# A decoder layer whose router moves into the output projection, with logits from unnormalised sums

## The chip, the cores and the metric

The kernel runs on one core of one Trainium2 chip. The metric is the device time of a run in microseconds. The program is written for the engines by hand: TensorE (PE, with its weight loads as PEld), VectorE (DVE), ScalarE (ACT), GpSimd (POOL) and SyncE (SP) each have their own list of instructions, and meet by semaphores.

## The reference, cut to what matters

One layer handles 1088 tokens of 1024 features: 1024 of a prompt and 64 of eight decoded sequences. After attention and retention, which the change leaves alone, the rest of the layer is this:

```
h      = x + mix @ w_out                           # output projection and residual
u      = h * rsqrt(mean(h*h) + eps) * ln2_g
g      = softmax(u @ w_group)                      # 4 groups, the best one is kept
el     = (u @ w_expert)[best group]                # 8 experts of it, the best two are kept
weight = g[best] * softmax(el)[two best] / their sum
y      = sum over the two experts e of weight_e * (silu(u @ w_gate[e]) * (u @ w_up[e])) @ w_down[e]
out    = h + y
```

There are 32 experts, each with two matrices of 1024 x 256 and one of 256 x 1024. 1088 tokens with two experts each make 2176 (token, expert) pairs.

## The kernel before

The program is a row of stages. Each is a block in which every engine runs its own list; a stage ends when all lists have ended, and its semaphores are freed before the next one begins (L67 to L80).

- First stage, `first_norm_and_index` (L96): the first norm and the indexer's projection. SP's list also writes zeros over the unused rows of the DRAM tensor `y_rows` (L142 to L145) and waits for them; POOL stores the indexer's keys (L274).
- Attention and retention stages follow; they are not touched.
- `output_projection` (L1592): nine tiles of tokens, eight of 128 and a last one, the sample tile, of 64. For each tile PE multiplies the mixed heads by `w_out` in two halves (L1649; the sample tile in one go, L1640), DVE adds x into `h` (L1720), ACT and DVE find 1/rms (L1697 to L1725), DVE writes `xn = h / rms` with its features permuted (L1726), PE turns `xn` (eight transposes, L1660), DVE takes the turned tile with `ln2_g` multiplied in (`take_turned`, L1708), and PE makes 36 logits a token (L1669). PE's order is written by hand: between the halves of tile i it turns tile i-1, behind them it makes the logits of tile i-1 (L1673 to L1687). POOL stores h and xn to DRAM. SP loads the weights of the first four experts meanwhile.
- `route` (L1742): all nine tiles at once. DVE picks group and experts in some 70 linked steps (each waits for the step before it, by `Chain`, L83), PE counts how many tokens before each one chose the same expert (its rank, L1783 to L1797), DVE turns this into a row of the experts' table (`pos`), POOL scatters token numbers into a list in DRAM with 18 indirect DMAs (L1820), and SP reads the list back (L1779).
- `experts` (L1906): an expert has a slot of 96 rows; four slots are a round of three units of 128 rows. Eight rounds hold the 32 experts; further rounds for tokens beyond 96 of an expert (overflow) run only if there are any, by a count read at run time (L1942 to L1950). For unit n PE runs the gate and up product G(n) (L2041), turns the rows of unit n+1 (L2010), runs the down product of unit n-1 (L2026) and turns h of unit n (L2049). POOL's list gathers the rows of `xn` by token number (L1977 to L1983), unit n+3 as soon as unit n is turned. ACT takes y of a unit from PSUM and stores 128 rows to `y_rows` (L2064 to L2066). SP loads weights into the four slots as they come free.
- `combine` (L2113): for every tile POOL gathers two rows of `y_rows` a token (L2138), DVE adds them with their weights to h (L2147, L2151), SP stores the sum (L2128).

POOL's list is in order: its copy of 128 token numbers, a wait, and the indirect DMA are

```
nc.gpsimd.tensor_copy(ids[:, v:v + 1], M["token"][:, column]).then_inc(ids_ready, 1)
pool.wait_ge(ids_ready, n + 1)
pool.sem_inc(gathers, 1)
pool.indirect_dma_start(xg[:, v, :], None, S["xn"], bass.IndirectOffsetOnAxis(ap=ids[:, v:v + 1], axis=0)
```

In the run shown no expert has more than 96 tokens: the weights of 32 experts are loaded and 24 units are computed.

## Time and profile before

| | |
|---|---|
| median of three runs | 1546.89 us (1546.77 to 1551.08) |
| the profiled execution | 1550.25 us, of which the span from first to last instruction is 1548.2 us |
| mean granted TensorE clock | 0.936 |
| busy | PE 1339.8 us (87%), PEld 693.3, DVE 752.9 (49%), ACT 495.3, POOL 162.1 |
| output projection | 985.9 to 1142.0 us |
| router | 1142.0 to 1191.6 us |
| experts | 1191.6 to 1503.5 us |
| combine | 1503.5 to 1548.2 us |

The span is one execution on the chip, in microseconds from its first instruction. Engines are busy when they execute, not when they wait or issue a DMA from SP or ACT. A matmul's weights are loaded by PEld beside PE's work.

Columns of the views below. Busy time by stretch: start and end, length, busy us and instructions of PE, PEld, DVE, ACT and POOL, the granted TensorE clock, the busy share of the DMA engines, GB/s. Timeline: start, duration, engine (SPq is SP's queue), line, operation, output <- inputs; in brackets the idle time before it and what ended it. Waits: who waited for whom, total us, times, longest. Costliest groups: count, then busy us and mean ns of one, then idle us before it and what ended it. DMA issues: the last number is the median us from issue to landing.

### The profile page before, as it was taken

To read this page: it belongs to the slowest core of one execution; us is meant where nothing else is said; L and a number is where in the kernel's file an instruction comes from. 1 tells how busy PE (TensorE), PEld (TensorE's weight loads), DVE (VectorE), ACT (ScalarE), POOL (GpSimd) and SP (SyncE) were. 2 spreads that over 40 slices of the span, in tenths; PEclk is the share of its full clock that TensorE was granted. 3 is DMA by queue.
4 is the path that set the end of the run, shared out by engine and by line. 5 is a ranking of instruction groups with operands and counts; after the bars stand their busy time and mean duration, and the time that the engine had idled before them with its cause. 6 is when DMAs were issued, how large, how long until landed. Compare 5 with 4: busy or idle time off the path is not lost. (4 is left out here: it accounts for less than half of the span.)

```text
span 1548.2 us, 23208 instructions
## 1 busy us (share of the span) xinstructions
PE 1339.8 (87%) x8813; PEld 693.3 (45%) x8827; DVE 752.9 (49%) x1908; ACT 495.3 (32%) x945; POOL 162.1 (10%) x211
## 2 busy tenths in 40 slices
PE   7799899999998999799959999799930999999960
PEld 5534355455554444366536766355520333333320
DVE  3244365886876889577746656022251111111115
ACT  3244235535556752266633332010000111111110
POOL 0110000000000000000033331000005100110014
PEclk9999999999999999899979999699965999999995
DMA  7955030001130000300039999476211799999968
GB/s 190 331 175 153 8 75 1 1 4 25 61 112 16 28 27 14 136 1 2 2 93 404 418 418 415 149 279 250 75 42 34 265 417 423 422 422 422 422 258 318
DMA packets 88025, 282.78 MB, mean 183 GB/s; under 512 B 35768, under 2 KB 37464, under 8 KB 67288
## 3 DMA queue, kind: packets, MB, share of 16 engines
q1 hardware_dynamic: 62272, 160.67, 28.4%
q0 software_dynamic: 21168, 107.01, 18.1%
q10 hardware_dynamic: 4496, 13.91, 2.2%
q8 instruction: 56, 0.92, 0.2%
q14 instruction: 33, 0.27, 0.1%
HBM read 240.03 MB, written 46.65 MB: 185 GB/s over the span
## 5 line engine op out<-in xcount | busy, mean ns | idle before, releaser
L687 PE MATMUL x_psZ<-w,uT 128*128 128x512 f32 (+1 forms) x960 | 365.6, 562 | 6.6 <-PEq L73 6.6
L687 PEld LDWEIGHTS x_psZ<-w,uT 128*128 128x128 f32 (+1 forms) x960 | 159.3, 184 | 185.5 <-issue 179.5
L2041 PE MATMUL e_psG<-e_wgu,e_xT 128*32 128x512 f32 x1536 | 171.2, 598 | 8.0 <-DMA e_wgu<-in_w_up 6.4
L2106 DVE TENSOR_TENSOR e_h<-e_gate,e_psG 128x256 f32<-128x256 f32 x24 | 14.7, 612 | 248.9 <-ACT e_gate L2073 248.9
L1649 PE MATMUL o_ps<-o_w,k_mixT 128*128 128x512 f32 x256 | 114.8, 603 | 6.7 <-DMA o_w<-in_w_out 6.7
L1145 DVE TENSOR_SCALAR_CACHE_REDUCE x_junk<-sc,x_mid 128x384 bf16<-128x384 f32 (+3 forms) x128 | 109.2, 909 | 1.1
L2041 PEld LDWEIGHTS e_psG<-e_wgu,e_xT 128*32 128x32 f32 x1536 | 48.7, 110 | 113.5 <-issue 113.5
L2026 PE MATMUL e_psY<-e_wd,e_hT 128*32 128x512 f32 x768 | 87.4, 595 | 1.8 <-ACT e_hT L2079 1.8
L1401 PE MATMUL s_psK<-k_identity,s_ring 128*128 128x128 f32 x512 | 65.4, 283 | 18.6 <-DMA s_ring<-in_cache_k,k_quarter_id 18.5
L401 PE MATMUL x_psG<-uT,k_mixT 128*128 128x384 f32 (+1 forms) x192 | 72.6, 497 | 7.7 <-PEq L73 7.7
L1649 PEld LDWEIGHTS o_ps<-o_w,k_mixT 128*128 128x128 f32 x256 | 48.2, 193 | 63.0 <-issue 54.2
L1128 ACT ACTIVATE mask_s<-sc_s,x_nmid 64x2112 bf16<-64x2112 f32 x32 | 65.7, 2052 | 21.4 <-DVE x_nmid L1141 21.2
L1401 PEld LDWEIGHTS s_psK<-k_identity,s_ring 128*128 128x128 f32 x512 | 59.0, 146 | 25.1 <-DMA s_ring<-in_cache_k,k_quarter_id 23.6
L1480 ACT ACTIVATE s_kcT<-s_psK 128x512 f32<-128x512 f32 x64 | 37.3, 593 | 98.1 <-PE s_psK L1401 98.1
L2010 PE MATMUL e_psX<-k_identity,e_xg 128*128 128x128 f32 x200 | 28.2, 286 | 43.7 <-DMA e_xg<-xn_rows,e_ids 43.7
L1128 ACT ACTIVATE mask_s<-sc,x_nmid 128x1024 bf16<-128x1024 f32 x64 | 59.8, 935 | 2.1
L670 POOL DMA_DIRECT2D out<-x_nat x9 | 4.9, 549 | 521.6 <-DVE x_nat L1019 521.6
L1697 ACT ACTIVATE o_xn<-o_h 128x1024 f32<-128x1024 f32 (+1 forms) x9 | 9.5, 1057 | 151.8 <-DVE o_h L1720 151.8
L1282 ACT ACTIVATE w<-a_psT 128x512 f32<-128x512 f32 (+3 forms) x96 | 43.3, 486 | 42.8 <-PE a_psT L1232 42.6
L2064 ACT ACTIVATE e_y<-e_psY 128x1024 f32<-128x1024 f32 x24 | 24.6, 1023 | 100.8 <-PE e_psY L2026 100.8
L2073 ACT ACTIVATE e_gate<-e_psG 128x256 f32<-128x256 f32 x24 | 9.2, 384 | 147.6 <-PE e_psG L2041 147.6
L1512 DVE COPY s_kcT<-s_psK 128x512 f32<-128x512 f32 x64 | 43.4, 689 | 24.7 <-PE s_psK L1401 24.7
(327 smaller groups left out, 1978.7 us busy)
## 6 DMA issues: line engine op xcount, KB each, us to landing
e_wgu<-in_w_gate SPq DMA_DIRECT2D x32, 1024.0 KB, 13.4
e_wgu<-in_w_up SPq DMA_DIRECT2D x32, 1024.0 KB, 15.6
e_wd<-in_w_down SPq DMA_DIRECT2D x32, 1024.0 KB, 12.8
w<-in_w_in SPq DMA_DIRECT2D x6, 2048.0 KB, 9.4
y_rows<-e_y ACTq DMA_DIRECT2D x24, 512.0 KB, 8.1
y_rows<-n_blank SPq DMA_DIRECT2D x18, 512.0 KB, 14.5
skew<-bias_rows SPq DMA_DIRECT2D x8, 576.0 KB
n_x<-in_x_prompt SPq DMA_DIRECT2D x8, 512.0 KB, 4.2
```

The lines of the kernel that those rows point to most:

```text
L401: mm = nc.tensor.matmul(psG[q % 2][:, :width(t)], w[:, k, b * P:(b + 1) * P], A["uT"][:, k, t * P:t * P + width(t)], start=(k == 0), stop= ...
L687: mm = nc.tensor.matmul(psZ[u % 2][rows, :of.stop - of.start], A["uT"][:, k, cols_of(i)], w[:, c, k, of], start=(k == 0), stop=(k == KD - ...
L1128: nc.scalar.activation(junk_act[:n, :view(i).shape[1]], view(i), ACT.Sign, bias=nmid[:n, i:i + 1], accum_out=count[:n, i:i + 1]).then_inc( ...
L1145: nc.vector.tensor_scalar(junk[:, junk_at[j]:junk_at[j + 1]], view(i), mid[:, i:i + 1], None, ALU.is_ge, ALU.add, accum_out=count[:, i:i + ...
L1282: nc.scalar.activation(probT[:, u % 2, hh, b0:b0 + nb, :], psT[:, t % 2, :nb, :], ACT.Copy).then_inc(t_taken, 1)
L1401: mm = nc.tensor.transpose(psK[:, pr, r * P:(r + 1) * P], ring[:, slot, r, pair(pr)], A["identity"][:, :])
L1480: nc.scalar.activation(kcT[:, c % 2, pr, :], psK[:, pr, :], ACT.Copy).then_inc(k_taken[0], 1)
L1512: nc.vector.tensor_copy(kcT[:, c % 2, pr, :], psK[:, pr, :]).then_inc(k_taken[1], 1)
L1649: mm = nc.tensor.matmul(ps[:n, i % 2, half * 512:(half + 1) * 512], A["mix"](i)[:, k, :], w[:, k, half * 512:(half + 1) * 512], start=(k = ...
L2010: mm = nc.tensor.transpose(psX[:, half, k, :], xg[:, slot, (4 * half + k) * P:(4 * half + k + 1) * P], A["identity"][:, :])
L2026: mm = nc.tensor.matmul(psY[strip(s), c * 512:(c + 1) * 512], hT[:, slot, f, strip(s)], wd[:, slot_of(slot, s), f, c * 512:(c + 1) * 512], ...
L2041: mm = nc.tensor.matmul(psG[strip(s), v, :].rearrange("p (c f) -> p c f", c=2), xT[:, v, k, strip(s)], wgu[:, slot_of(v, s), :, k, :], sta ...
```

## The change

1. `route` and the zeros of the first stage are gone.
2. PE turns `h` itself, read at a step of eight features, as soon as the sums are there; the logits are scaled by 1/rms when DVE takes them from PSUM. `xn` is still written and stored.
3. In the output projection DVE routes each tile: `choose` (group and experts, 24 linked steps) one tile behind, `find_places` (11 linked steps) two tiles behind. PE counts ranks tile by tile (`rank`) and builds the list of places by a product of two one-hot matrices (`enter`), so the list needs no DRAM unless there is overflow.
4. The overflow's list (24 slots) is made inside the experts' second round: POOL issues 2 x 9 indirect DMAs, whose indices are all out of range where nothing overflows, reads 2304 numbers back and takes two steps on them, all in its list between scatters and gathers. DVE's part (`count_slots`, `place_overflow`, `weigh`) runs in the first round.
5. Unused rows of a slot have an index out of range, so that gathers and stores skip them; `xg` is set to zero once. y is stored by POOL, scattered to the row of its (choice, token). In POOL's list unit n's gather is followed by the scatter of unit n-3, which waits for ACT's copy.
6. `combine` loads y in order, by plain DMAs from SP and ACT into 18 buffers, and stores from both.

The diff, cut:

```diff
-            sp.wait_ge(blank_ready, 1)
-            for r in range(NE * CAP, SLOTS * CAP, P):
-                sp.dma_start(S["y"][r:r + P, :], blank[:, :]).then_inc(cleared, 16)
-            sp.wait_ge(cleared, 16 * (SLOTS - NE) * CAP // P)
...
             def turn(i):
                 n = rows_of(i)
-                pe.wait_ge(xn_ready, i + 1)
+                pe.wait_ge(h_ready, i + 1)
...
-                    mm = nc.tensor.transpose(psT[:, k, :n], xn[:n, i % 2, k * P:(k + 1) * P], A["identity"][:n, :n])
+                    mm = nc.tensor.transpose(psT[:, k, :n], h[:n, i % 2, :].rearrange("t (p k) -> t k p", k=KD)[:, k, :], A["identity"][:n, :n])
...
+            def rank(i, logits_before):
+                n = rows_of(i)
+                pe.wait_ge(both_ready, i + 1)
+                pe.wait_ge(lg_taken, logits_before)
...
+                nc.tensor.matmul(rank_ps(i), A["above_b"][:n, :n], both[:n, i % 2, :], start=True, stop=False, skip_group_check=True)
+                nc.tensor.matmul(rank_ps(i), A["ones_b"][:, :n], before[:, i % 3, :], start=False, stop=True, skip_group_check=True
+            def enter(i):
+                n = rows_of(i)
+                pe.wait_ge(placed, i + 1)
+                for c in range(2):
+                    mm = nc.tensor.matmul(R["list_ps"][:, :NU], at_place[:n, i % 2, c, :], of_unit[:n, i % 2, c, :],
...
                 if i == NT:
-                    project_sample()
+                    project_sample(range(6))
                     turn(i - 1)
+                    rank(i - 2, i - 1)
+                    project_sample(range(6, KD))
                 else:
                     project_half(i, 0)
                     if i:
                         turn(i - 1)
+                    if i >= 2:
+                        rank(i - 2, i - 1)
                     project_half(i, 1)
                 if i:
                     logits(i - 1)
+                if i >= 3:
+                    enter(i - 3)
             turn(NT)
             logits(NT)
+            rank(NT - 1, TILES)
+            enter(NT - 2)
+            rank(NT, TILES)
+            enter(NT - 1)
+            total()
+            enter(NT)
...
+                V.tensor_scalar(lg, lg_ps[:n, i * NR:(i + 1) * NR], rstd[:n, i:i + 1], None, ALU.mult).then_inc(lg_taken, 1)
...
             for i in range(TILES):
                 n = rows_of(i)
                 if i:
                     take_turned(i - 1)
+                if i >= 2 and i < NT:
+                    find_places(i - 2)
                 dve.wait_ge(y_ready, i + 1)
...
                 ins.then_inc(h_ready, 1)
+                if i == NT:
+                    find_places(NT - 2)
                 dve.wait_ge(squared, i + 1)
...
+                if 0 < i < NT:
+                    choose(i - 1)
             take_turned(NT)
+            choose(NT - 1)
+            choose(NT)
+            find_places(NT - 1)
+            find_places(NT)
...
-def route(nc, S, A, M, ps):
...
-def experts(nc, S, A, M, E):
+def experts(nc, S, A, M, E, R):
...
-                pool.indirect_dma_start(xg[:, v, :], None, S["xn"], bass.IndirectOffsetOnAxis(ap=ids[:, v:v + 1], axis=0)
-                                        ).then_inc(x_loaded[v], 16)
+                pool.indirect_dma_start(xg[:, v, :], None, S["xn"], bass.IndirectOffsetOnAxis(ap=ids[:, v:v + 1], axis=0),
+                                        bounds_check=TOK - 1, oob_is_err=False).then_inc(x_loaded[v], 16)
+            def scatter(v, column, n):
+                pool.wait_ge(y_taken, n + 1)
+                nc.gpsimd.tensor_copy(rows[:, v:v + 1], M["place"][:, column]).then_inc(rows_ready, 1)
+                pool.wait_ge(rows_ready, n + 1)
+                pool.sem_inc(scatters, 1)
+                pool.indirect_dma_start(S["y"], bass.IndirectOffsetOnAxis(ap=rows[:, v:v + 1], axis=0), y[:, v, :], None,
+                                        bounds_check=2 * TOK - 1, oob_is_err=False).then_inc(y_stored[v], 16)
...
                 gather(v, bass.ds(n, 1), n)
+                if not (isinstance(it, int) and it == 0):
+                    scatter(v, bass.ds(n - UNITS, 1), n - UNITS)
+            def overflow(it, v):
+                if it == 1 and v >= 1:
+                    c = v - 1
+                    pool.wait_ge(tok_ready, c + 1)
+                    pool.wait_ge(pos_ready, c + 1)
+                    for i in range(TILES):
+                        m, q = rows_of(i), c * TILES + i
+                        if q >= 6:
+                            pool.wait_ge(listed[q % 6], 16 * (q // 6))
+                        pool.indirect_dma_start(S["token_list"], bass.IndirectOffsetOnAxis(ap=M["pos"][:m, c, i:i + 1], axis=0),
+                                                tok[:m, c, i:i + 1], None, bounds_check=MORE * CAP - 1, oob_is_err=False).then_inc(listed[q % 6], 16)
+                    if c == 1:
+                        for j in range(6):
+                            pool.wait_ge(listed[j], 16 * (2 * TILES // 6))
...
+                            pool.dma_start(M["place"][:, NU:], S["token_list"].rearrange("(s c) o -> c (s o)", c=P)).then_inc(read, 16)
+                        pool.wait_ge(read, 16)
...
+            last = rounds(pool, body, unrolled=2, between=overflow)
...
-                act.wait_ge(y_taken, n + 1)
-                act.dma_start(S["y"][bass.ds(n * P, P), :], y[:, slot, :]).then_inc(y_stored[slot], 16)
...
+            for v in range(UNITS):
+                V.memset(xg[:, v, :], 0.0).then_inc(blank, 1)
             take_tokens(0, 0)
-            rounds(dve, body)
+            rounds(dve, body, between=lambda it, v: (count_slots, place_overflow, weigh)[v]())
...
+        load = lambda engine, c, i: engine.dma_start(y[:rows_of(i), c, i, :], S["y"][c * TOK + i * P:c * TOK + i * P + rows_of(i), :]
...
             for i in range(TILES):
+                load(sp, 0, i)
+            for i in range(0, TILES, 2):
                 sp.wait_ge(ready, i + 1)
```

The steps of `choose` up to `both` (what `rank` waits for) are one copy of the logits, three times four to find the first largest value, four to pick out the experts' logits and strike out the first choice, and three to write the choices: 19 with the first; five more follow.

## Rows read from the trace of the kernel before

**Rows 1.** Busy time by stage: router, experts, combine.

```profile
1142.00:1191.60 49.60, 2.31 (x54) 2.06 (x54) 21.91 (x74) 1.73 (x3) 18.87 (x21) 0.50 0.07 1
1191.60:1503.50 311.90, 291.27 (x2552) 98.23 (x2552) 42.79 (x74) 44.24 (x73) 28.73 (x50) 0.98 0.93 379
1503.50:1548.20 44.70, 0.00 (x0) 0.00 (x0) 23.04 (x18) 0.00 (x0) 20.50 (x18) 0.50 0.84 300
```

**Rows 2.** Timeline of a tile of the output projection.

```profile
1046.83 1.04 PE L1660 MATMUL o_psT<-k_identity,o_xn 128*128 128x128 f32 x8
...
1054.78 1.22 DVE L1720 TENSOR_TENSOR o_h<-o_ps,o_x 128x1024 f32<-128x1024 f32 x1 [5.64 <-PE o_ps L1649]
...
1056.28 7.11 PE L1649 MATMUL o_ps<-o_w,k_mixT 128*128 128x512 f32 x16
...
1057.84 1.34 DVE L1726 TENSOR_SCALAR o_xn<-o_h,o_rstd 128x1024 f32<-128x1024 f32 x1
...
1063.23 1.04 PE L1660 MATMUL o_psT<-k_identity,o_xn 128*128 128x128 f32 x8
```

**Rows 3.** Who waited for whom on SP's queue.

```profile
SPq L101 <- DMA y_rows<-n_blank: 13.6, 1, 13.6
```

**Rows 4.** Timeline of the end of the first stage.

```profile
61.98 0.95 POOL L274 DMA_DIRECT2D out<-nat  x1 [2.31 <-DVE wi L212]
...
69.75 1.28 ACT L476 ACT_TABLE_LOAD   x1 [7.18 <-PEq L73]
```

**Rows 5.** POOL's stores of the first stage, issue to landing.

```profile
DMA to landing us min/median/max: 1.7/5.5/6.3
```

**Rows 6.** Timeline from the sample tile through the router to the experts' first gather.

```profile
1121.96 7.09 PE L1640 MATMUL o_ps<-o_w,k_mixT 128*64 128x512 f32 x32
...
1159.43 0.17 DVE L1888 TENSOR_TENSOR g_s<-g_s 128x9 f32<-128x9 f32 x1
1159.63 0.17 DVE L1889 TENSOR_TENSOR g_s<-g_s 128x9 f32<-128x9 f32 x1
...
1185.70 0.38 SPq L1779 DMA_DIRECT2D m_token<-token_list  x1
1191.62 0.18 POOL L1979 COPY e_ids<-m_token 128x1 uint32<-128x1 uint32 x1 [7.13 <-POOLq L73]
...
1192.64 1.01 POOL L1982 DMA_INDIRECT e_xg<-xn_rows,e_ids  x1 [0.84 <-POOL e_ids L1979]
```

**Rows 7.** DMA issues of the router; last column: median us to landing.

```profile
token_list<-g_tok,m_pos POOLq DMA_INDIRECT x18, 2.2
...
m_token<-token_list SPq DMA_DIRECT2D x1, 21.0 KB, 5.0
```

**Rows 8.** Costliest groups from 1010 to 1548 us.

```profile
L1820 POOL DMA_INDIRECT token_list<-g_tok,m_pos x18 | 18.0, 1001 | 23.3 <-DVE m_pos L1892 18.1 <-issue 5.2
...
L1726 DVE TENSOR_SCALAR o_xn<-o_h,o_rstd 128x1024 f32<-128x1024 f32 (+1 forms) x9 | 12.2, 1351 | 0.3
...
L2147 DVE SCALAR_TENSOR_TENSOR k_mixT<-c_ya,m_weight,k_mixT 128x1024 f32<-128x1024 f32 x8 | 10.3, 1285 | 24.6 <-DMA c_ya<-y_rows,m_pos 24.6
```

**Rows 9.** Timeline of the experts: G(0), G(2), ACT's copy of y(1).

```profile
1199.73 8.50 PE L2041 MATMUL e_psG<-e_wgu,e_xT 128*32 128x512 f32 x64 [0.87 <-DVE e_xT L2097]
...
1222.54 7.08 PE L2041 MATMUL e_psG<-e_wgu,e_xT 128*32 128x512 f32 x64
...
1234.28 1.02 ACT L2064 ACTIVATE e_y<-e_psY 128x1024 f32<-128x1024 f32 x1 [4.21 <-PE e_psY L2026]
```

**Rows 10.** Busy time of one experts' round and of a stretch of combine.

```profile
1282.40:1318.30 35.90, 34.64 (x309) 11.67 (x312) 5.18 (x9) 5.24 (x9) 3.44 (x6) 1.00 1.02 422
1528.00:1536.00 8.00, 0.00 (x0) 0.00 (x0) 5.72 (x5) 0.00 (x0) 1.87 (x2) 0.50 1.03 418
```

**Rows 11.** Who waited for whom in the experts, 1191 to 1504 us.

```profile
PE e_psG L2041 <- DMA e_wgu<-in_w_up: 6.4, 5, 1.3
```

**Rows 12.** The tile of the experts' gathered rows, from issue to landing.

```profile
DMA to landing us min/median/max: 4.2/8.8/10.9
```

More of the change, by code:

```diff
@@ L270, in _ @@
         def _(pool):
-            nc.gpsimd.memset(blank[:, :], 0.0).then_inc(blank_ready, 1)
             for i in range(TILES):
@@ L1636, in _, with project_sample @@
         def _(pe):
-            def project_sample():
-                for k in range(KD):
+            def project_sample(ks):
+                for k in ks:
                     for rows, of in column_groups(NT, D):
@@ new lines, in find_places @@
+            def find_places(i):
+                n = rows_of(i)
+                dve.wait_ge(rank_ready, i + 1)
+                r = R["rank"][:n, :, i]
+                V.tensor_copy(ranks[:n, :], rank_ps(i)).then_inc(rank_taken, 1)
+                dve.wait_ge(rank_taken, i + 1)
+                link(V.tensor_tensor(prod[:n, :, :], R["pick"][:n, :, i, :], ranks[:n, :].unsqueeze(1).to_broadcast([n, 2, NE]), ALU.mult))
+                link(V.tensor_reduce(r, prod[:n, :, :], AX_X, ALU.add))
+                link(V.tensor_tensor(at[:n, :], r, starts[:n, i % 2, :], ALU.add))
+                link(V.scalar_tensor_tensor(value[:n, :], r, float(CAP), row_value[:n, :, i], ALU.is_lt, ALU.mult))
+                link(V.tensor_tensor(past[:n, :, :], unit_ends[:n, :].unsqueeze(1).to_broadcast([n, 2, NU]),
+                                     at[:n, :].unsqueeze(2).to_broadcast([n, 2, NU]), ALU.is_le))
+                link(V.tensor_reduce(unit[:n, :], past[:n, :, :], AX_X, ALU.add))
+                link(V.scalar_tensor_tensor(place[:n, :], unit[:n, :], -float(P), at[:n, :], ALU.mult, ALU.add))
+                if i >= 2:
+                    dve.wait_ge(listed, i - 1)
+                link(V.tensor_tensor(at_place[:n, i % 2, :, :], place_id[:n, :].unsqueeze(1).to_broadcast([n, 2, P]),
+                                     place[:n, :].unsqueeze(2).to_broadcast([n, 2, P]), ALU.is_equal))
+                for c in range(2):
+                    ins = V.tensor_scalar(of_unit[:n, i % 2, c, :], A["expert_id"][:n, :NU], unit[:n, c:c + 1], value[:n, c:c + 1],
+                                          ALU.is_equal, ALU.mult)
+                    if c == 0:
+                        link(ins)
+                ins.then_inc(placed, 1)
+                dve.wait_ge(placed, i + 1)
@@ L1711, in _ @@
+            link(V.memset(before[:, 0, :], 0.0))
+            for name in ("pick", "rank", "group_gap", "second_gap"):
+                link(V.memset(R[name][tuple([slice(None)] * len(R[name].shape))], 0.0))
+            link(V.tensor_scalar(expert_at[:, :], A["expert_id"][:, :], float(CAP), None, ALU.mult))
             for i in range(TILES):
@@ L1924, in experts @@
         xg = sb("xg", [P, UNITS, D])
-        ids = sb("ids", [P, UNITS], U32)
+        ids, rows, second = sb("ids", [P, UNITS], U32), sb("rows", [P, UNITS], U32), sb("second", [P, (SLOTS - NE) * CAP // P], U32)
+        MORE = SLOTS - NE
+        over, more_slots = sb("over", [P, 3, NE]), sb("more_slots", [P, NE, MULTIPLES])
+        extra, ovx, left = sb("extra", [P, MORE, NE]), sb("ovx", [P, MORE]), sb("left", [P, 1])
+        prod, s4 = sb("prod", [P, TILES, NE]), sb("s4", [P, 2, TILES])
+        tok = sb("tok", [P, 2, TILES], U32)
+        totals_ready, pos_ready, tok_ready, read = sem("totals_ready"), sem("pos_ready"), sem("tok_ready"), sem("read")
+        exps_ready, dve_done, second_ready, blank = sem("exps_ready"), sem("dve_done"), sem("second_ready"), sem("blank")
+        listed = [sem(f"listed{j}") for j in range(6)]
         xT = sb("xT", [P, UNITS, KD, P])
@@ L1990, in body @@
                 gather(v, bass.ds(n, 1), n)
-            last = rounds(pool, body)
+                if not (isinstance(it, int) and it == 0):
[14 more added lines that the diff above has]
+                            pool.wait_ge(listed[j], 16 * (2 * TILES // 6))
+                        with nc.allow_non_contiguous_dma(reason="one row id per partition"):
+                            pool.dma_start(M["place"][:, NU:], S["token_list"].rearrange("(s c) o -> c (s o)", c=P)).then_inc(read, 16)
+                        pool.wait_ge(read, 16)
+                        nc.gpsimd.tensor_scalar(second[:, :], M["place"][:, NU:], float(TOK), float(TOK), ALU.is_ge, ALU.mult).then_inc(second_ready, 1)
+                        pool.wait_ge(second_ready, 1)
+                        nc.gpsimd.tensor_tensor(M["token"][:, NU:], M["place"][:, NU:], second[:, :], ALU.subtract).then_inc(second_ready, 1)
+                        pool.wait_ge(second_ready, 2)
+            for c in range(2):
+                nc.gpsimd.iota(tok[:, c, :], [[P, TILES]], base=c * TOK, channel_multiplier=1).then_inc(tok_ready, 1)
+            last = rounds(pool, body, unrolled=2, between=overflow)
             pool.wait_ge(x_turned, last * UNITS + 1)
@@ L1997, in _ @@
             gather(0, slice(0, 1), last * UNITS + UNITS)
+            for v in range(UNITS):
+                scatter(v, bass.ds(last * UNITS + v, 1), last * UNITS + v)
+            for v in range(UNITS):
+                pool.wait_ge(y_stored[v], last * 16 + 16)
         @block.tensor
@@ new lines, in place_overflow @@
+            def place_overflow():
+                for c in range(2):
+                    link(V.tensor_tensor(prod[:, :, :], R["pick"][:, c, :, :], over[:, 2, :].unsqueeze(1).to_broadcast([P, TILES, NE]), ALU.mult))
+                    link(V.tensor_reduce(s4[:, 0, :], prod[:, :, :], AX_X, ALU.add))
+                    link(V.tensor_scalar(s4[:, 1, :], R["rank"][:, c, :], float(CAP), float(2 * MORE * CAP), ALU.is_lt, ALU.mult))
+                    link(V.tensor_tensor(s4[:, 0, :], s4[:, 0, :], R["rank"][:, c, :], ALU.add))
+                    link(V.tensor_tensor(s4[:, 0, :], s4[:, 0, :], s4[:, 1, :], ALU.add))
+                    V.tensor_copy(M["pos"][:, c, :], s4[:, 0, :]).then_inc(pos_ready, 1)
+                    dve.wait_ge(pos_ready, c + 1)
```

341 lines of the change are left out of this document (153 added, 188 removed).

## The prediction

> **The bound.** I read busy time by stage first [rows 1]. The router takes 49.6 us with TensorE busy 2.31 us and DMA at 1 GB/s: it is one chain of small steps. The experts take 311.9 us, TensorE busy 291.27 and DMA 93%: two limits close together. In combine TensorE rests, DVE has 23.04 us of work in 44.7, DMA is at 84%. Then the timeline of a tile in the output projection [rows 2]: turns start at 1046.83 and 1063.23, a period of 16.40 us, TensorE without a gap, DVE and ACT mostly idle. So work put beside the tiles is free while it fits there; what follows the last tile is not. In the experts, what POOL's queue holds back counts as soon as a gather comes late.
>
> **First stage.** SP waits 13.6 us for 18 transfers of zeros [rows 3], and the next stage starts at 69.75. The latest other work is POOL's store, issued at 61.98 [rows 4], landing 1.7 to 6.3 us later [rows 5]. A stage change costs 0.9: the id list issued at 1185.70 landed 5.0 later, the next operation came at 1191.62 [rows 6, 7]. With landings of 1.7 to 5.5 (the median) the stage ends at 64.6 to 68.4, a gain of 1.4 to 5.1. I take -4.0: the stores compete with the clears, so it is nearer the short landing.
>
> **Projection, TensorE.** New per tile: rank (two matmuls) and enter (two fp32 matmuls, two passes each), six instructions, at 0.13 us as in the turn (8 in 1.04 us [rows 2]). Ahead of the sample tile that is six ranks and five enters, 1.6 + 2.6 = 4.2. The turn now reads h at a step of 8 elements. No row shows such a read on TensorE. A DVE pass that writes 1024 elements at a stride takes 1351 ns, one with all in order 1285 [rows 8], 5% more at 1.3 ns an element, and the turn needs only about 1.0 ns a column. I take 0.2 us a turn, 1.6 for eight; the bounds are 0 and a doubling, 1.04 a turn. Shift of the sample tile: 5.8.
>
> The Trainium skill (SBUF — State Buffer, under Door 1) says that memory lines there are 16 bytes and that an access to a new line each time pays a penalty; h's step is 32 bytes. If that doubled the turns they would cost 9.4 instead of 1.8 in all. No row before decides this; it is rival B.
>
> **Projection, DVE.** choose has 24 linked steps, find_places 11. Small linked steps start 0.20 us apart [rows 6]; the router's mean, with sizes up to 768, is 21.91/74 = 0.30 [rows 1]. The new ones have 1 to 96 elements (one has 256), nearer the first: 0.22, so 5.3 and 2.65 us. The cover: with t0 = 1056.28, the start of a tile on TensorE, xn ends at 1057.84 + 1.34 = t0 + 2.9 [rows 2]; enter delays t0 by 0.5, hence t0 + 2.4. The 19 steps to `both` end at t0 + 6.6, and rank wants it after the turn, t0 + 6.95 + 1.04 = 8.0. The rest of choose, take_turned and find_places end by t0 + 12.0, before the next sums at 15.3. Cost nothing; past 0.29 us a step, TensorE would wait in every tile. DVE's first memsets, three small tables on SP's queue and POOL's clearing of the list come before the first sums, while TensorE works on the first tile: nothing, unless a table delays x of the third tile, which SP asks for only after those sums.
>
> **Stage end.** From the sample tile's start, 6/8 of its 7.09 us [rows 6], turn, rank and the rest put its sums at 8.7. Then DVE is alone: add 1.4, three find_places 8.0, norm 2.1, take_turned 0.7, choose 5.3 + 5.1, total and the last three steps 1.1, waits for TensorE 0.6: 24.3, ending at 33.0. With shift and stage change 5.8 + 33.0 + 0.9 = 39.7, where now 1191.62 - 1121.96 = 69.66 pass [rows 6]: -30.0. About 75 steps lie there; at 0.20 it is -31.5, at 0.30 -24.
>
> **Experts, edges.** At the start the first gather waits for the first memset of xg, 1024 elements, priced as the 1285 ns pass: +1.2. The exponentials lie before the first gate, 8.5 us away [rows 9]. count_slots, place_overflow and weigh (5.1, 3.8, 1.1 us at such prices) fall between DVE's tasks of 12 us apart. Bytes: a round of 35.9 us moves 422 GB/s [rows 10], TensorE waits 6.4 us in all for weights [rows 11]. Gathers and stores shrink from 3072 rows to the 2176 real ones, a round from 15.7 to 14.8 MB, 37.2 to 35.1 us: now under TensorE's 35.9. I take -5 (0 if skipped rows cost as much, -6.4 at best). The last store leaves through POOL, whose copy and pause take 1.0 [rows 6]: +1.0.
>
> **Experts, POOL.** It is passed by 24 scatters, 18 list DMAs and the list's reading, all ahead of later gathers. Count from G(0) = 1199.73; G(2) is at 22.81, a unit takes 11.97 (35.9/3), so G(4) 46.75 and G(5) 58.72. y(1) is in SBUF at 1235.30, 35.6 [rows 9]. A copy, pause and indirect DMA take 2.0 [rows 6]; a list DMA 1.00 and a pause of 5.2/18: 1.29 [rows 8].
> Scatter(1) ends at 37.6, nine list DMAs at 49.2. Gather(5) starts its DMA at 50.2 and lands 4.2 to 10.9 later [rows 12]; turn(5) wants it at G(4) + 7.08 = 53.8, so it may be up to 7 late. Scatter(2) ends at 53.2, nine more list DMAs at 64.8, landed 2.2 later [rows 7], 67.0. Reading the list took 5.0 with idle DMA [rows 7]; now the gate and up weights of two experts (4.2 MB, 10 us at 422 GB/s) are asked for at the end of G(5), just before: 5 to 15, I take 10. Two POOL steps 0.4, copy and pause 1.0, landing 5.5 (the weights are through by then): gather(6) at 84. Turn(6) wants it at G(5) + 7.08 = 65.8. 18 us late on TensorE, gather(5)'s lateness contained. With the shortest terms it is 12, with the longest 28.5, and about none if a DMA with no index in range is nearly free. TensorE then restarts slowly: the first G took 8.50 against 7.08 [rows 9], +1.4. Experts: 1.2 - 5 + 1.0 + 18 + 1.4 = +16.6.
>
> **Combine.** 13.4 MB (two y rows in, one sum out per token) at the 418 GB/s of its best stretch [rows 10] take 32 us, with 5 around them for first and last landing and the stage change: 37 for 44.7, -7.7 (0 to -10). DVE's 23 us lie beneath.
>
> **Sum.** -4.0 - 30.0 + 16.6 - 7.7 = -25.1: span 1548.2 to 1523.1, profiled execution 1550.25 to 1525.2. That execution lies 3.4 above the median of the runs, 1546.89, which so becomes 1522. From no change a measurement here can tell about 0.3%, 4.6 us.
>
> **Rivals.**
> A: list DMAs without an index in range cost POOL little. For: they move nothing. Against: the present ones move 4 bytes an index and still cost 1.29. Then turn(6) is in time: 1522 - 19.4 = 1503.
> B: strided turns at twice the price, 7.6 more than I took: 1530. For: the rule above; against: DVE's 5%.
> C: the list is slower still, since POOL must write 2304 four-byte transfers. Turn(6) comes 28 to 45 late: 1532 to 1549, about 1540. The Trainium skill (DMA: Bandwidth & Descriptors, Queues, rings and completion order) says each DMA engine alternates between queues packet by packet, so small ids would queue behind weight rows. What speaks against the worst: TensorE's own wait dries up the weights.
> D, slower than before: gathers late in every unit, because each now follows a scatter. y(n-3) is in SBUF at G(n-1) + 0.8, scatter 2.0, copy and pause 1.0: gather(n+1) starts at G(n-1) + 3.8 and is wanted at 11.97 + 7.08 = 19.05. It may take 15.2 us; the longest now is 10.9 [rows 12]. Beyond that each us costs about 18 units x 1 us; from 16.9 on the kernel is over 1551.5. For: one queue, full DMA. Against: fewer bytes than now.
>
> **Chances.** Forecast 0.53, A 0.15, B 0.11, C 0.13, D 0.08. Faster: all but D and the upper part of C, 0.87; same 0.05; slower 0.08. The range reaches from A's middle to C's middle, 1502 to 1542, leaving out half of A, part of C and D, about 0.2; the bounds of the step price (+6) and of combine lie within.
>
> **Signs.** Right: no router stage; about 34 us from the sample tile to the next stage; TensorE idle before its turns of the sixth and seventh unit (15 to 20 us together) and nowhere else in the experts, weight waits near zero; combine about 37. Wrong: waits of rank for `both` in each tile, turns over 1.3 us, gathers late after the second round, or POOL's list DMAs well under 1 us.

## The result and the profile after

The kernel before has a median of 1547.43 us (6 runs, 1544.61 to 1551.08), the changed kernel 1535.40 us (6 runs, 1530.36 to 1541.26): a ratio of 0.9918, 95% interval 0.9897 to 0.9940, 12.0 us less. The forecast was 25.1 us less. The sign and the range held; less than half of the gain came.

The profiled execution of the changed kernel took 1532.11 us, its span 1530.2 against 1548.2 before, 18.0 less. Of these, 5.8 lie between the first stage and the output projection, in code that the change doesn't touch: the sampler's stage there took 190.6 us in the profiled execution before, 185.4 in this one, and 183.2 to 189.0 in the profiled executions of the eight kernels below, all of which have it unchanged. The rest, cut at the same places in both traces:

| part of the trace | before, us | after, us | difference | forecast |
|---|---|---|---|---|
| first stage, to the next stage's first operation | 69.75 | 66.15 | -3.6 | -4.0 |
| output projection's start to the sample tile | 136.1 | 139.7 | +3.6 | +5.8 |
| sample tile to POOL's first operation in the experts | 69.7 | 36.0 | -33.7 | -35.8 |
| from there to the first gate matmul, G(0) | 8.1 | 9.4 | +1.3 | +1.2 |
| G(0) to the end of the last copy of y | 299.6 | 319.4 | +19.8 | +14.4 |
| from there to combine's first load | 4.8 | 11.7 | +6.9 | +1.0 |
| combine, from its first load | 44.0 | 37.5 | -6.5 | -7.7 |
| sum | | | -12.2 | -25.1 |

So nearly all that the change was to gain came, and the experts gave back more than was forecast, in two places: between G(0) and the last copy, and behind it.

Busy time by stretch of the changed kernel, to be read beside [rows 1]: the experts, the time between their last copy and combine, combine.

```profile
1152.10:1481.00 328.90, 295.94 (x2552) 99.66 (x2552) 54.48 (x107) 43.30 (x76) 78.34 (x119) 0.94 0.85 336
1481.00:1492.60 11.60, 0.00 (x0) 0.00 (x0) 0.00 (x0) 0.00 (x0) 1.16 (x2) 0.58 0.09 36
1492.60:1530.20 37.60, 0.00 (x0) 0.00 (x0) 22.78 (x18) 0.00 (x0) 0.00 (x0) 0.50 0.93 356
```

TensorE's share and the DMA's share in the experts have both fallen: neither is the bound at every moment any more. In the stretch of 11.6 us all engines rest but for 1.16 us of POOL's last copy and issue, and DMA is at 9%.

TensorE's timeline of a tile in the output projection, beside [rows 2]; then DVE's of the same tile.

```profile
1106.06 1.04 PE L1677 MATMUL o_psT<-k_identity,o_h 128*128 128x128 f32 x8
1106.94 0.18 PE L1701 MATMUL lg_ps<-o_both,k_above_b 128*128 128x32 bf16 x1
...
1106.99 7.11 PE L1666 MATMUL o_ps<-o_w,k_mixT 128*128 128x512 f32 x16
...
1115.65 0.60 PE L1709 MATMUL list_ps<-o_of_unit,o_at_place 128*128 128x24 f32 x4
1116.18 5.37 PE L1656 MATMUL o_ps<-o_w,k_mixT 128*64 128x512 f32 x24
```

```profile
1097.21 1.23 DVE L1849 TENSOR_TENSOR o_h<-o_ps,o_x 128x1024 f32<-128x1024 f32 x1 [2.96 <-PE o_ps L1666]
...
1101.42 0.25 DVE L1782 TENSOR_SCALAR o_lgs<-lg_ps,o_rstd 128x36 f32<-128x36 f32 x1
...
1105.57 0.19 DVE L1795 TENSOR_TENSOR o_both<-r_pick 128x32 bf16<-128x32 f32 x1
...
1114.20 1.23 DVE L1849 TENSOR_TENSOR o_h<-o_ps,o_x 128x1024 f32<-128x1024 f32 x1 [2.96 <-PE o_ps L1666]
```

The period is 1114.20 - 1097.21 = 16.99 us, where it was 16.40: 0.6 for enter, next to nothing for rank. The turn of h at a step of 8 elements takes 1.04 us, as the turn of xn did, and what follows it starts 0.88 us after it (1106.06 to 1106.94), as before (1014.04 to 1014.92). What has become slower is the load of its rows as weights, which PEld does beside the products. First the changed kernel's (ns, shortest, median, longest of 72), then before's:

```profile
L1677 PEld LDWEIGHTS o_psT<-k_identity,o_h x72: 183/189/204, 1004.8 to 1131.2; 128*128 128x128 f32 x64, 64*128 64x128 f32 x8
```

```profile
L1660 PEld LDWEIGHTS o_psT<-k_identity,o_xn x72: 138/141/222, 1013.6 to 1136.5; 128*128 128x128 f32 x64, 64*128 64x128 f32 x8
```

A load takes 189 ns instead of 141, and TensorE does not wait for it. `both` is done at 1105.76, rank starts at 1106.94, behind the turn; DVE still rests 2.96 us ahead of each sum. The steps of the router fit beside the tiles.

TensorE in the experts, at the two places where it stands still (the square bracket at a line's end gives the idle time before it and what ended it):

```profile
1222.83 1.96 PE L2047 MATMUL e_psX<-k_identity,e_xg 128*128 128x128 f32 x8 [7.03 <-DMA e_xg<-xn_rows,e_ids]
1224.72 4.62 PE L2063 MATMUL e_psY<-e_wd,e_hT 128*32 128x512 f32 x32
...
1251.90 1.96 PE L2047 MATMUL e_psX<-k_identity,e_xg 128*128 128x128 f32 x8 [15.19 <-DMA e_xg<-xn_rows,e_ids]
1253.80 5.44 PE L2063 MATMUL e_psY<-e_wd,e_hT 128*32 128x512 f32 x32
...
1266.54 1.09 PE L2047 MATMUL e_psX<-k_identity,e_xg 128*128 128x128 f32 x8
1267.56 3.64 PE L2063 MATMUL e_psY<-e_wd,e_hT 128*32 128x512 f32 x32
```

The turns of the sixth and seventh unit wait 7.03 and 15.19 us for their gathers, 22.2 together. The work right behind takes 1.96 + 4.62 and 1.96 + 5.44 us, where an undisturbed unit has 1.09 + 3.64: 4.5 us more. The granted clock tells why (busy time by stretch; the third number from the end is the clock):

```profile
1203.70:1215.80 12.10, 12.10 (x110) 3.97 (x106) 1.72 (x3) 1.68 (x3) 7.30 (x9) 1.00 0.87 339
...
1222.80:1229.60 6.80, 6.78 (x42) 2.84 (x42) 1.38 (x2) 0.18 (x1) 3.17 (x4) 0.71 0.68 272
...
1251.90:1259.50 7.60, 7.60 (x42) 3.00 (x42) 1.38 (x2) 0.19 (x1) 0.00 (x0) 0.63 0.15 61
```

After a pause TensorE works at first at the lower of its two levels, 1.2 instead of 2.4 GHz (the turn takes nearly twice its 1.09 us): 0.71 and 0.63 of full speed over turn and down product, 1.00 in a unit with no pause. Pauses and slow restart make 26.7 us. The waits for gate and up weights, 6.4 us before [rows 11], are gone from the list of waits: -6.4 + 26.7 = 20.3, about the 19.8 of the table.

POOL's timeline between these turns shows what held the gathers back:

```profile
1209.27 0.98 POOL L2010 DMA_INDIRECT token_list<-e_tok,m_pos  x1 [1.80 <-DMA token_list<-e_tok,m_pos]
...
1227.74 0.98 POOL L2010 DMA_INDIRECT token_list<-e_tok,m_pos  x1 [3.02 <-DMA token_list<-e_tok,m_pos]
...
1230.31 0.92 POOL L2010 DMA_INDIRECT token_list<-e_tok,m_pos  x1 [0.30 <-issue]
1235.10 1.30 POOL L2016 DMA_DIRECT2D m_place<-token_list  x1 [3.87 <-DMA token_list<-e_tok,m_pos]
1240.75 0.31 POOL L2018 TENSOR_SCALAR e_second<-m_place 128x18 uint32<-128x18 uint32 x1 [4.35 <-DMA m_place<-token_list]
...
1243.73 1.15 POOL L1980 DMA_INDIRECT e_xg<-xn_rows,e_ids  x1 [0.92 <-POOL e_ids L1977]
```

The list DMAs cost POOL 0.98 us and a pause of 0.30 each, as before, although no index of theirs is in range here. What is new are the waits for their landings, 1.80, 3.02 and 3.87 us, and the 4.35 for the read.

And the end of the experts (timeline, then two instructions of the stage's `with` line, L1902, under which the end of its block stands; this view also shows what only the sequencers do):

```profile
1479.92 1.02 ACT L2101 ACTIVATE e_y<-e_psY 128x1024 f32<-128x1024 f32 x1 [3.92 <-PE e_psY L2063]
...
1482.14 0.98 POOL L1988 DMA_INDIRECT y_rows<-e_y,e_rows  x1 [0.86 <-POOL e_rows L1985]
1492.66 1.96 SPq L2205 DMA_DIRECT2D c_y<-y_rows  x4
```

```profile
L1902 ACTq DRAIN  x1: 8/8/8, 1485.6 to 1485.6; - x1
L1902 POOLq DRAIN  x1: 5627/5627/5627, 1485.7 to 1485.7; - x1
```

The last scatter is issued by 1483.12 and has landed by 1485.6, when ScalarE, which waits for it, goes on. Then POOL drains for 5.63 us, and only then does the barrier let the other engines go. In the kernel before, POOL drained too:

```profile
L1919 POOLq DRAIN  x1: 10427/10427/10427, 1452.5 to 1452.5; - x1
```

That was over at 1462.9, with 40 us of the experts still to come; ScalarE stored last, and its drain is 8 ns.

### The profile page after: what moved, and what is told of

It reads as the page before. It is cut to its first block and busy times, and to the rows that moved or that the text cites. A ratio compares the mean times of both kernels' runs of the same rounds, so it can differ in the third digit from the quotient of the medians.

```text
span 1530.2 us, 23557 instructions
## 1 busy us (share of the span) xinstructions
PE 1349.0 (88%) x8829; PEld 697.6 (46%) x8829; DVE 807.4 (53%) x2191; ACT 492.8 (32%) x945; POOL 173.2 (11%) x244
## 3 DMA queue, kind: packets, MB, share of 16 engines
q10 hardware_dynamic: 2848, 7.88, 1.4%
```

## The experiments

All eight start from the changed kernel. Where a text says Q, K and so on, these are the theories as named in it. The forecast's own theory was Q: the gathers are late because 18 list DMAs and a read stand ahead of them in POOL's queue.

**No list.** The condition of `overflow` and all beneath it go.

```diff
             def overflow(it, v):
-                if it == 1 and v >= 1:
-                    c = v - 1
...
+                return
```

> The changed kernel without the overflow list in the experts: GpSimd's 18 list DMAs, the reading of the list and the two steps behind it are left out (the part of the routing that serves experts with more than 96 tokens). Numbers of the changed kernel: 319.4 us from the first gate matmul (G(0)) to the last copy of y, in it TensorE idle 7.03 and 15.19 us before its turns of the sixth and seventh unit, and 4.5 us more in the turns and down products right behind these two pauses. Theory Q (those gathers stand behind the list in GpSimd's queue): both pauses go, 26.7 us less, 292.7 from G(0) to the last copy, whole kernel near 1535.4 - 26.7 = 1508.7. Rival K (the gathers are late because the DMA engines are full at this place): the pauses shrink by less than half, 306 us or more remain, 1522 or more. Side question, TensorE's waits for gate and up weights (6.4 us before the change, 0 after): if they went because fewer bytes move, they stay under 1 us here; if they went because the two pauses let the weights run ahead, about 6 us come back and the stretch takes 299, the kernel 1515.

Measured: 1510.49 us (4 runs, 1505.4 to 1512.71), ratio to before 0.9750 (0.9717 to 0.9783), 25 us under the changed kernel. From G(0) to the last copy it is 293.3 us (292.7 expected). Whom TensorE waited for in the experts and the end of the output projection, the first lines (us in total, times, longest):

```profile
PE e_psX L2028 <- DMA e_xg<-xn_rows,e_ids: 9.1, 1, 9.1
PE list_ps L1709 <- DVE o_of_unit L1824: 3.9, 2, 2.2
PE e_psG L2059 <- DVE e_xT L2114: 1.6, 2, 0.9
```

The 9.1 us are the wait for the very first gather. Both pauses are gone and with them the slow restarts: Q holds, K falls. No wait for weights comes back without the pauses either; so the pauses hadn't hidden them. The experts of this kernel are 6.3 us shorter than those of before, which is the 6.4 of [rows 11].

**List read later.** The read moves from behind the 18th list DMA to behind the scatter that follows the seventh unit's gather; its two steps stand a unit later, and POOL's rounds are written out up to there.

```diff
-                    if c == 1:
+                if it == 2 and v == 0:
                     for j in range(6):
                         pool.wait_ge(listed[j], 16 * (2 * TILES // 6))
...
+                if it == 2 and v == 1:
                     pool.wait_ge(read, 16)
...
-            last = rounds(pool, body, unrolled=2, between=overflow)
+            last = rounds(pool, body, unrolled=3, between=overflow)
```

> The changed kernel with the reading of the list moved: asked for after the gather of the seventh unit, its two steps one unit later; the 18 list DMAs stay where they are. Theory Q with the reading as the larger part: the seventh unit's gather starts when GpSimd has issued the last list DMA (1231.2 in the changed kernel's trace, instead of 1243.7), so the pause before its turn falls from 15.19 to 2 to 5 us, the one before the sixth unit's turn stays 7.0; 12 us less in the experts, whole kernel about 1523. Rival I (the issuing of 18 DMAs is what counts, and reading is short): the pause falls by 3 us or less, whole kernel 1532 or more. Rival K (full DMA engines): the pause stays over 10.

Measured: 1520.21 us (4 runs, 1519.65 to 1523.47), ratio 0.9827 (0.9799 to 0.9855); 302.7 us from G(0) to the last copy, 16.6 less than in the changed kernel. TensorE's timeline around the two turns:

```profile
1227.81 1.97 PE L2048 MATMUL e_psX<-k_identity,e_xg 128*128 128x128 f32 x8 [7.88 <-DMA e_xg<-xn_rows,e_ids]
1229.70 5.62 PE L2064 MATMUL e_psY<-e_wd,e_hT 128*32 128x512 f32 x32
...
1242.62 1.09 PE L2048 MATMUL e_psX<-k_identity,e_xg 128*128 128x128 f32 x8
```

The pause before the sixth unit stays (7.88), the one before the seventh is gone altogether, where 2 to 5 us of it were expected: its gather starts at 1237.39, and the first pause has pushed the turn that wants it back to 1242.62. So 16.6 of the 26.7 us go with the read and the wait for it, and some 10 stay with the first nine DMAs; behind their pause, the second nine make none of their own. Q holds with the reading as the larger part; I falls.

**No drain.** One argument.

```diff
-        block = ctx.enter_context(nc.Block())
+        block = ctx.enter_context(nc.Block(no_gpsimd_drain=True))
```

> The changed kernel with the experts' block ended without GpSimd's drain instruction; nothing else. In the changed kernel 11.7 us pass from the end of the last copy of y to combine's first load, and GpSimd's drain of 5.63 us, begun after the last scatter has landed, lies in them. Theory E (the drain is on the path because GpSimd is now the last engine): 11.7 falls to about 6.1, whole kernel about 1530. Rival B (the barrier and the clearing of this stage's semaphores, or the write of the scattered rows, take that time whatever GpSimd does before): 11 to 12 stay, 1535.

Measured: 1528.64 us (4 runs, 1524.88 to 1531.22), ratio 0.9882 (0.9853 to 0.9911). The end of the experts:

```profile
1477.57 1.02 ACT L2101 ACTIVATE e_y<-e_psY 128x1024 f32<-128x1024 f32 x1 [3.92 <-PE e_psY L2063]
...
1484.66 0.32 SPq L2205 DMA_DIRECT2D c_y<-y_rows  x1
```

1484.66 - 1478.59 = 6.07 us where it was 11.72: E to the tenth. The landing of the scatter and the barrier, which B blamed, are in these 6.1. The medians differ by 6.8 us, and the runs of the two kernels overlap by 0.9; the exact figure is that of the trace.

**No wait ahead of the drain.** POOL's last three waits go; ScalarE has the same ones.

```diff
                 scatter(v, bass.ds(last * UNITS + v, 1), last * UNITS + v)
-            for v in range(UNITS):
-                pool.wait_ge(y_stored[v], last * 16 + 16)
```

> The changed kernel with GpSimd's own three waits at the end of the experts left out (ScalarE waits for the same three landings), so that its drain begins when the last scatter is issued and not when it has landed, 2.4 us earlier. If the drain has a length of its own, about 5.6 us: 11.7 us between the last copy of y and combine's first load fall to about 9.3. If it runs until some time after the landing of what GpSimd issued: 11.7 stay. If it only waits for landings and its 5.63 us were something else: 6 to 7. Whole kernel within 0.4% of the changed one in each case.

Measured: 1533.27 us (4 runs, 1528.23 to 1533.88), ratio 0.9897 (0.9866 to 0.9928). From the last copy's end, 1484.35, to combine's first load, 1493.52, it is 9.17 us, as the first case said. The drain, in the same view of L1902:

```profile
L1902 POOLq DRAIN  x1: 6841/6841/6841, 1485.3 to 1485.3; - x1
```

It is entered earlier, at 1485.3, and is over at 1492.1, 5.6 us after the scatter's issue ended at 1486.53. So the time is its own and doesn't depend on the landing here.

**List spread.** The same DMAs, two behind the scatter of each unit, where POOL is idle for 7.8 us.

```diff
-                if it == 1 and v >= 1:
-                    c = v - 1
...
+                n = it * UNITS + v
+                for q in range(2 * (n - 4), 2 * (n - 3)) if 4 <= n < 4 + TILES else ():
+                    c, i = q // TILES, q % TILES
...
+                if n == 4 + TILES:
...
+                if n == 5 + TILES:
...
-            last = rounds(pool, body, unrolled=2, between=overflow)
+            last = rounds(pool, body, unrolled=5, between=overflow)
```

> The changed kernel with the same 18 list DMAs spread out: two behind the scatter of each of nine units (the fifth to the thirteenth unit of GpSimd's queue), the list read one unit later and its two steps a unit after that. Nothing is left out. The kernel without the list has a median of 1510.5 us, GpSimd idle 7.8 us in each unit, no pause of TensorE in the experts. Theory Q (the pauses come from 18 DMAs and a read standing together ahead of two gathers): two list DMAs take 2.6 of these 7.8 us, so no pause over 0.5 us; what is left of the list is a longer drain at the end (5.63 against 4.07 us), whole kernel about 1512. Rival P (each list DMA costs the path something wherever it stands, through the DMA engines or the issue): pauses or weight waits of 0.5 us or more in several of the nine units, 5 us or more in all, 1517 or more.

Measured: 1506.02 us (5 runs, 1504.93 to 1511.12), ratio 0.9734 (0.9718 to 0.9750); 294.6 us from G(0) to the last copy, 1.3 more than without any list. POOL's timeline of one unit:

```profile
1215.46 1.02 POOL L1988 DMA_INDIRECT y_rows<-e_y,e_rows  x1 [0.86 <-POOL e_rows L1985]
1216.79 0.99 POOL L2010 DMA_INDIRECT token_list<-e_tok,m_pos  x1 [0.30 <-issue]
1218.09 0.99 POOL L2010 DMA_INDIRECT token_list<-e_tok,m_pos  x1 [0.30 <-issue]
...
1220.15 1.06 POOL L1980 DMA_INDIRECT e_xg<-xn_rows,e_ids  x1 [0.88 <-POOL e_ids L1977]
1226.39 0.18 POOL L1985 COPY e_rows<-m_place 128x1 uint32<-128x1 uint32 x1 [5.19 <-ACT e_y L2102]
```

No gather is late; TensorE waits 1.1 us in all for weights. The list's cost lay in its place, not in its work: P falls. With the drain of the changed kernel still there (5.63 us), nothing was left out to get this. That the median lies 4.5 us under the one of the kernel without the list is not shown to be an effect of the list: from G(0) to the end the trace takes 343.6 us here and 341.9 there, and the ranges of the runs overlap.

**List spread, no drain.** Both edits together.

> The spread list and, with it, the experts' block ended without GpSimd's drain. Both gains add if they are independent: 6.1 us between the last copy of y and combine's first load (as without the drain alone), no pauses; 5.6 us below the spread kernel, about 1506.5, 29 below the changed kernel and 40 below the kernel before. If the drain's time is only moved (combine then begins while GpSimd still works on it and its first loads come late): combine's own length grows from 37.5 to 40 or more and the time stays at 1510 to 1512.

Measured: 1503.26 us (5 runs, 1499.91 to 1505.20), ratio 0.9708 (0.9690 to 0.9726): 43 us under the runs of the kernel before beside it (median 1546.39), 32 under the changed one, the fastest of all. In the traces the two gains add: 294.8 us to the last copy, 6.2 behind it, 37.6 in combine, so the drain's time is not moved. The medians of the two spread kernels lie 2.8 us apart, not 5.6; their runs overlap by 0.3 us, and the sampler's stage alone varies by more.

What TensorE still waits for in its experts is the first gather, 9.2 us in the list of waits, and little else: 1.6 for xT, 1.2 for weights.

**Turn xn again.** The part that the change is named for, undone alone.

```diff
-                pe.wait_ge(h_ready, i + 1)
+                pe.wait_ge(xn_ready, i + 1)
...
-                    mm = nc.tensor.transpose(psT[:, k, :n], h[:n, i % 2, :].rearrange("t (p k) -> t k p", k=KD)[:, k, :], ...
+                    mm = nc.tensor.transpose(psT[:, k, :n], xn[:n, i % 2, k * P:(k + 1) * P], ...
...
-                V.tensor_scalar(lg, lg_ps[:n, i * NR:(i + 1) * NR], rstd[:n, i:i + 1], None, ALU.mult).then_inc(lg_taken, 1)
+                V.tensor_copy(lg, lg_ps[:n, i * NR:(i + 1) * NR]).then_inc(lg_taken, 1)
```

> The changed kernel with one part undone: TensorE turns the normed rows xn, as before the change, not h at a step of 8 elements, and choose copies the logits instead of scaling them. In the tiles nothing waits (xn is ready well ahead of its turn); the turn itself stays at 1.04 us for full tiles either way. Only in the sample tile does the turn move behind the norm: DVE then waits for it before take_turned, about 1.3 us more between the sample tile's start and DVE's last step (34.3 us in the changed kernel). Theory S (DVE's 24 steps of choose for the tile before hide the logits, so that turning h directly is worth little): +1 to +2 us, whole kernel 1535 to 1538. Rival L (turning h directly shortens the chain by the norm and the root as well): +4 us or more, 1539 or more.

Measured: 1534.40 us (4 runs, 1530.81 to 1535.80), ratio 0.9911 (0.9889 to 0.9932): no difference to the changed kernel that the medians can tell. The trace can; the timeline of the sample tile's last stretch, of this kernel:

```profile
1116.64 5.37 PE L1656 MATMUL o_ps<-o_w,k_mixT 128*64 128x512 f32 x24
...
1131.87 1.11 PE L1677 MATMUL o_psT<-k_identity,o_xn 64*128 64x64 f32 x8 [0.80 <-DVE o_xn L1857]
```

```profile
1133.02 0.69 DVE L1765 TENSOR_TENSOR k_mixT<-o_psT,k_ln_gT 128x512 f32<-128x512 f32 x1 [1.21 <-PE o_psT L1677]
...
1151.61 0.18 DVE L1871 TENSOR_TENSOR m_token<-m_place,o_second 128x24 uint32<-128x24 uint32 x1
```

DVE waits 1.21 us for the turn (0.18 in the changed kernel) and begins its last step 34.97 us after the sample tile's start, against 1150.31 - 1116.18 = 34.13 in the changed kernel: 0.8 us. S holds, a little under its figure; turning h directly is worth about 1 us of the 12. The gain at this place comes from having no router stage.

**All rows gathered.** Without the list, and with one DVE step behind the ids.

```diff
             link(V.tensor_tensor(M["token"][:, :NU], M["place"][:, :NU], second[:, :], ALU.subtract))
+            link(V.tensor_scalar(M["token"][:, :NU], M["token"][:, :NU], float(TOK - 1), None, ALU.min))
```

> The kernel without the list (18 list DMAs and their reading left out), with every gather moving all of its 128 rows: empty places take the id of the last token, where the changed kernel skips them. 896 of 3072 rows come back, 3.7 MB, 0.46 MB a round: 15.2 instead of 14.8 MB, 36.1 us at 422 GB/s against TensorE's 35.9. Theory F (the waits for weights went because skipped rows move nothing): 1 to 4 us of waits for weights in all come back, the kernel at 1511.5 to 1515. Rival O (they went because the stores of y left ScalarE's queue, or for another reason than bytes): waits of weights stay under 0.3 us, 1510.5. Under both, gathers land later than the 9.6 us of the changed kernel, without a pause.

Measured: 1511.30 us (4 runs, 1507.14 to 1515.72), ratio 0.9778 (0.9756 to 0.9799). Of the list of waits, to be read beside [rows 11]:

```profile
PE e_psG L2060 <- DMA e_wgu<-in_w_up: 2.5, 3, 1.0
```

2.5 us of waits for weights come back, with none in the kernel without the list and with skipped rows; it is 295.2 us from G(0) to the last copy against 293.3. POOL's DMA queue over the whole kernel (packets, MB, share of 16 engines), first with skipped rows, then with all:

```profile
q0 software_dynamic: 21584, 103.29, 17.6%
```

```profile
q0 software_dynamic: 21584, 106.99, 18.1%
```

3.70 MB more in the same number of packets: 906 rows of 4 KB, the 896 of the 24 units and 10 of a 25th gather at the end, which repeats the first. So a skipped row moves none of its 4 KB, and its bytes account for part of the 6.4 us. The skipped rows of the stores may be the rest, and so may the stores' move to POOL's queue; neither was put back. F holds by its waits, against O; its time was 1511.5 at least, and 1511.30 can't be told from O's 1510.5.

## Why the prediction was wrong

Point by point, by its own steps:

- **First stage** (-4.0): -3.6. Right.
- **Projection, TensorE** (+5.8): +3.6. enter costs 0.53 each, five ahead of the sample tile, near the forecast's 2.6. rank is nearly free (0.05 us from its first matmul to the next product, at 1106.94), and the strided turn costs no time on TensorE: 1.04 us before and after. Some 0.6 is a longer wait for the first rows of `w_out` (7.3 us against 6.7 in all). Of the two bounds for the turn the lower one held, and rival B falls, though not because the stride is free: a load of h takes 189 ns against 141, a third more, and 141 again in the kernel that turns xn, but it is hidden beside the products. The 5% for DVE, from which the forecast took its price, compared two different operations. The Trainium skill (SBUF — State Buffer, under Door 1) says that each access to a new 16-byte line pays a penalty; the loads at a step of 32 bytes fit that, and the turn's time doesn't show it.
- **Projection, DVE** (no cost): right, to the step: from the first of choose to the end of `both` 4.3 us, rank doesn't wait, 0.19 us in the sample tile alone.
- **Stage end** (-30.0 with the shift): -33.7 + 3.6 = -30.1. Right. That it is right to 0.1 is luck: DVE's chain was 34.3 us long instead of 33.0 and the stage change 1.7 instead of 0.9, and the smaller shift made up for both.
- **Experts, edges.** Start +1.2: +1.3. Weight waits -5: -6.4, the far bound; that bytes are the reason is shown for the gathers' share, 2.5, and open for the rest. **"The last store leaves through POOL, whose copy and pause take 1.0: +1.0" is the first step that failed**: +6.9. The copy, pause and issue are there (2.2 us), but the step looked only at what POOL does up to its last DMA. It didn't ask what an engine does at the end of a block, which had been hidden as long as POOL wasn't the last. The kernel without the drain gives 5.65 of the 6.9 back; the 1.25 left are near the forecast's 1.0.
- **Experts, POOL** (18 late, +1.4 for the restart): the mechanism was right, to the units in which it shows. **The second step that failed is its size**: 22.2 us of pauses and 4.5 of slow restart, 26.7 in place of 19.4. Counted from G(0), forecast and trace:

| | forecast | trace |
|---|---|---|
| scatter(1) issued | 37.6 | 38.2 |
| nine list DMAs issued | 49.2 | 51.2 |
| gather(5) starts its DMA | 50.2 | 52.3 |
| scatter(2) issued | 53.2 | 55.4 |
| nine more list DMAs issued | 64.8 | 69.7 |
| list landed | 67.0 | 73.5 |
| list read | 77 | 79.2 |
| gather(6) starts its DMA | 78.4 | 82.2 |
| gather(6) landed, turn(6) starts | 84 | 90.3 |

Of the 6.3 us at the end, 4.8 come from POOL's two waits for a list DMA six places back (1.80 and 3.02), which the forecast put at nothing because in the router stage a list DMA landed in 2.2 us [rows 7]. By the landings in the trace, the two list DMAs waited for took 8.5 and 9.7 us, and each stood behind a scatter in POOL's own DMA queue: the scatters issued at 1198.69 and 1215.96 landed at 1207.79 and 1226.32, the list DMAs behind them, issued at 1200.02 and 1217.29, at 1208.50 and 1226.98. In the kernel with the spread list, too, each list DMA landed 0.4 to 1.4 us behind the scatter ahead of it; in the router stage no scatter stood ahead. 1.7 us more went for the landing of the last list DMA. The one before it, issued at 1229.03, had no scatter ahead any more but 1 MB of weights beside it (issued at 1229.41, landed at 1234.17), and landed at 1234.34; the one of 1227.74 had neither and landed in 2.2. The landing of gather(6) took 2.7 more (8.2 instead of 5.5), small steps some 1.4; the read, taken at 10, was back in 5.7. Rival C had named small transfers held up by weight rows: that fits the last landing. The two waits ahead of it were for rows of POOL's own; how much the weights had slowed those, no run separates. The restart was taken from the first G at +1.4, once; there were two restarts and each slowed a turn and a down product, 1.85 and 2.67 us.
- **Combine** (37 us): 37.5. Right; the table shows -6.5 for -7.7 because it cuts before's combine at its first load, 0.7 later than the forecast did.
- **Rivals.** A falls (0.98 and 0.30 us a list DMA with no index in range), B falls, D falls (no gather late outside the two units). C is right in that the list is slower still, in part for its reason, and too high: turn(6) is 24.5 us behind its 65.8, where the forecast had 18 and C 28 to 45.

Deviations: list +7.3, tail +5.9, combine +1.2, first stage +0.4, weights -1.4, and about -0.5 in small parts: from -25.1 to -12.2, where the medians say -12.0.

## What to carry to other kernels

When work moves to another engine's queue, follow that queue in both directions: what now stands behind it (here two gathers behind 18 DMAs without an index in range), and what the engine still has to do when it becomes the last of its stage. Work that nobody needs soon is spread over the idle time of many rounds, a few instructions in each, with its reading a round behind its writing: the same list that cost 26 us in one place cost 1.3 when two of its DMAs stood in each unit. A price from an idle stage (2.2 us for a landing) is a lower bound where a scatter stands ahead in the same queue (8.5 and 9.7) or weights are under way, and a pause of TensorE costs its length and the slow start behind it.

## What the runs showed of the hardware

**POOL's drain.** Its length follows the number of DMAs that POOL has issued in the block, if all have landed. Two other blocks of the changed kernel, each in the view of its `with` line, then combine, where POOL issues none:

```profile
L102 POOLq DRAIN  x1: 805/805/805, 64.5 to 64.5; - x1
```

```profile
L1595 POOLq DRAIN  x1: 1599/1599/1599, 1134.9 to 1134.9; - x1
```

```profile
L2197 POOLq DRAIN  x1: 40/40/40, 1492.6 to 1492.6; - x1
```

The first two blocks have 9 and 19 DMAs of POOL, the experts 68 (5627 ns); without the list they have 49:

```profile
L1902 POOLq DRAIN  x1: 4069/4069/4069, 1466.0 to 1466.0; - x1
```

That is 89, 84, 83 and 83 ns a DMA, or 40 ns and 82 a DMA, which gives 778, 1598, 5616 and 4058. The list's 19 DMAs, 18 of them without an index in range, cost as much each as the gathers and scatters: 1.6 us of drain beside the rest. The rule is read from these lengths; the one test of it is the run without the list, 19 DMAs and 1558 ns less. Where a gather was still under way at a block's end, the drain was longer: 10.4 us with 25 DMAs in the experts before, whose last gather was issued at 1452.75 and landed at 1461.88. The Trainium skill (VectorE: DVE Perf Modes, The DRAIN you can't avoid) speaks of drains at a program's start and end as about 12 ns on all five engines. Those at a block's end here are others and differ by engine: in the experts 8 ns on ScalarE, 1005 on DVE, 2815 on PEld, 5627 on POOL.

**Skipped rows.** An indirect DMA whose indices are all out of range costs POOL's queue what any other costs, 0.98 us and the pause. On the DMA side a skipped row of 4 KB is still a packet, but one of 4 bytes: the kernel without the list has 79900 packets in all, whether its gathers skip rows or move them, but 31618 of them are under 512 bytes when they skip and 30712, 906 fewer, when they move. In the trace such a packet takes 9 ns, one of 4 KB about 167. The scatters' skipped rows are such packets too: the kernel that gathers all rows has 1680 packets of 4 bytes in POOL's queue in the experts, 16 for each of its 49 DMAs and 896 more.
